# The opening of a two-layer decoder trunk, rebuilt: norm weights by rows, input first, squares by token, two weight tiles at once

### Which function is being tuned?

```python
def rms_norm(x, g):
    y = xf * lax.rsqrt(jnp.mean(xf * xf, axis=-1, keepdims=True) + NORM_EPS)
    return (y * g.astype(jnp.float32)).astype(x.dtype)

def fox_attention(h, w_in, b_f, w_out):
    proj = h @ w_in                      # 1024 x (3*1024 + 16)
    q, k, v = ...                        # 16 heads of 64 each
    log_f = jax.nn.log_sigmoid((proj[..., 3 * hd_all:] + b_f).astype(jnp.float32))
    c = jnp.cumsum(log_f, axis=1).transpose(0, 2, 1)
    ...
    s = jnp.einsum('bhqd,bhkd->bhqk', q_blk, kt)
    s = s + c_blk[..., None] - c[:, :, None, :]
    ...                                  # causal mask, softmax, times v
    return o @ w_out

for i in range(DEPTH):
    h = rms_norm(x, norm_pre_mix[i])
    h = fox_attention(...) if i == 0 else swa_sink_attention(...)
    x = x + rms_norm(h, norm_post_mix[i])
    h = squared_relu_mlp(rms_norm(x, norm_pre_ffn[i]), mlp_w_up[i], mlp_w_down[i])
    x = x + rms_norm(h, norm_post_ffn[i])
```

### What was edited?

The norm weights are loaded as rows (64 rows of 128) and transposed by one TensorE instruction. The loads of x come before that of the first weight tile. ScalarE sums the squares of each token of each landed part of x, which gives one column for 128 tokens; the root is made on 128 x 4 values and spread over the partitions by a product of ones and a diagonal matrix. `h_hi` and `h_lo` are read from PSUM, and the copies to `xT` are moved. The first two weight tiles are multiplied together, the second three steps behind. The loads of the gate bias and the sinks go from ScalarE's queue to GpSimd's.

```diff
@@ -54,7 +54,8 @@
 RING = 4
 RAW = 2
 MLP_AHEAD = 2
-FIRST_SPLITS = (3, 6)
+FIRST = 2
+LAG = 3
 AHEAD = RING - 1
 
 F_CHUNK = 16
...
@@ -200,7 +203,9 @@
         mix = [bank(f"mix{i}") for i in range(2)]
 
         out_banks = acc + logit + trans + mix
-        x_banks = [mix[0], acc[0], acc[1], mix[1], logit[0], logit[1], trans[0], trans[1]]
+        x_banks = acc + mix + logit + trans
+        gain_rows = tmp[0:8 * KT, 3, 0:P]
+        x_squares = tmp[:, 1:3, :].rearrange("p a t -> p (a t)")
 
         c_dram = nc.dram_tensor("c_scratch", (HEADS, 2, SEQ), F32R).ap()
 
...
@@ -315,10 +325,10 @@
 
             w_in = fox_w_in[0]
 
-            load(W_FOX, w_in[:, FOX_IN - P:FOX_IN])
             xr = x.rearrange("a (b p) d -> p (a b) d", p=P)
             for b in range(NB):
                 sp.dma_start(x_in[:, b, :], xr[:, b, :]).then_inc(x_landed[b], 16)
+            load(W_FOX, w_in[:, FOX_IN - P:FOX_IN])
             for p in range(PAIRS):
                 for j in range(3):
                     load(W_FOX + 1 + 3 * p + j, w_in[:, j * QD + p * P:j * QD + (p + 1) * P])
...
@@ -393,7 +403,11 @@
             pool.wait_ge(const_done, 1)
 
+            with nc.allow_non_contiguous_dma(reason="small vector, one value a partition"):
+                pool.dma_start(b_f[P - HEADS:P, :], fox_b_f.rearrange("a h -> h a")).then_inc(small_landed, 16)
+            pool.dma_start(sinks[:, :], swa_sinks.broadcast_to([P, HEADS])).then_inc(small_landed, 16)
             pool.wait_ge(xt_ready, KT)
+            pool.wait_ge(x_ssq_done, NB)
             pool.dma_start(rope[2].bitcast(I32), positions.broadcast_to([P, SEQ])).then_inc(pos_landed, 16)
 
...
@@ -502,25 +516,23 @@
             def of(t):
                 return lambda k: t[:, k, :]
 
-            def stat(norm, k):
-
-                pe.wait_ge(sq_done, norm * KT + k + 1)
-                nc.tensor.matmul(mix[norm % 2][:, :], ones[:, :], tmp[:, k % 2, :], start=(k == 0),
-                                 stop=(k == KT - 1)).then_inc(stat_done, 1)
-
             def post_stat(norm):
 
                 pe.wait_ge(ssq_done, (norm // 2 + 1) * (KT - 2))
                 nc.tensor.matmul(mix[norm % 2][:, :], ones[:, :], rstd[:, :], start=True,
                                  stop=False).then_inc(stat_done, 1)
-                pe.wait_ge(sq_done, (norm + 1) * KT)
+                pe.wait_ge(sq_done, norm * KT)
                 nc.tensor.matmul(mix[norm % 2][:, :], ones[:, :], tmp[:, (KT - 1) % 2, :], start=False,
                                  stop=True).then_inc(stat_done, 1)
 
             pe.wait_ge(ident_done, 1)
+            pe.wait_ge(gain_landed, 64)
+            nc.tensor.transpose(trans[1][:, 0:8 * KT], gain_rows, ident[0:8 * KT, 0:8 * KT]).then_inc(gain_t, 1)
             for b in range(NB):
                 pe.wait_ge(x_landed[b], 16)
                 for k in range(KT):
+                    if b == 0 and k == KT - 1:
+                        pe.wait_ge(gain_done, 1)
                     mm = nc.tensor.transpose(x_banks[k][:, b * P:(b + 1) * P], x_in[:, b, k * P:(k + 1) * P],
                                              ident[:, :])
                     if b == NB - 1:
...
@@ -547,13 +557,35 @@
                         mm = project(n + i, g + i, of(h_hi), of(h_lo), k, k + 1, starts=False)
                         if k == KT - 1:
                             finish(mm)
-                if norm > 0:
-                    x_stat(norm)
-
-            pe.wait_ge(x_done, 3)
-            first_tiles(W_FOX, G_FOX, 0, 1)
+                x_stat(norm)
+
+            def spread_root():
+
+                pe.wait_ge(diag_done, 1)
+                pe.wait_ge(x_done, 3)
+                for b in range(NB):
+                    mm = nc.tensor.matmul(mix[0][:, b * P:(b + 1) * P], ones[:, :], tmp[:, 0, b * P:(b + 1) * P],
+                                          start=True, stop=True)
+                mm.then_inc(spread_done, 1)
+
+            pe.wait_ge(x_done, FIRST)
+            for step in range(KT + LAG):
+                for i in range(FIRST):
+                    k = step - LAG * i
+                    if not 0 <= k < KT:
+                        continue
+                    if i == 0:
+                        pe.wait_ge(h_done, max(k + 1, FIRST))
+                    if k == 0:
+                        pe.wait_ge(wlo_done, W_FOX + i + 1)
+                    mm = project(W_FOX + i, G_FOX + i, of(h_hi), of(h_lo), k, k + 1, starts=False)
+                    if k == KT - 1:
+                        finish(mm)
+                if step == KT - 1:
+                    spread_root()
             pe.wait_ge(const_done, 1)
+            pe.wait_ge(x_done, 4)
             nc.tensor.transpose(mix[1][:, 0:1], freq_row[0:1, :], ident[0:1, 0:1]).then_inc(freq_t, 1)
 
@@ -646,7 +678,7 @@
 
-            steps(0, 3 * KT + 6)
+            steps((FIRST - 1) * KT, (4 - FIRST) * KT + 6)
             fox_logits(0, 0)
             fox_logits(0, 1)
             steps(3 * KT + 6, 2)
...
@@ -902,27 +929,40 @@
                     nc.scalar.activation(h_hi[:, k, :], xT[:, k, :], ACT.Copy,
                                          scale=gains[:, kind, layer, k:k + 1]).then_inc(hh_done, 1)
                     squares(norm, k, xT[:, k, :], x_done, i * KT + k + 1)
-                    if k in splits:
-                        split(1 + splits.index(k))
                 for i in range(ahead):
                     split(n + i)
                 root(norm)
 
             nc.scalar.preload_act_table_set("natural_log_exp_and_others")
-            with nc.allow_non_contiguous_dma(reason="small vectors, feature-major"):
-                for i, g in enumerate((norm_pre_mix, norm_post_mix, norm_pre_ffn, norm_post_ffn)):
-                    for layer in range(2):
-                        sc.dma_start(gains[:, i, layer, :], g[layer].rearrange("(k p) -> p k", p=P)).then_inc(
-                            gain0_landed if i == layer == 0 else small_landed, 16)
-                sc.wait_ge(ident_done, 1)
-                sc.dma_start(b_f[P - HEADS:P, :], fox_b_f.rearrange("a h -> h a")).then_inc(small_landed, 16)
-            sc.dma_start(sinks[:, :], swa_sinks.broadcast_to([P, HEADS])).then_inc(small_landed, 16)
-            split(0)
+            for i, g in enumerate((norm_pre_mix, norm_post_mix, norm_pre_ffn, norm_post_ffn)):
+                sc.dma_start(gain_rows[2 * KT * i:2 * KT * (i + 1), :],
+                             g.rearrange("l (k p) -> (l k) p", p=P)).then_inc(gain_landed, 16)
+            for b in range(NB):
+                sc.wait_ge(x_landed[b], 16)
+                if b:
+                    sc.wait_ge(x_ssq_done, b)
+                nc.scalar.activation(x_squares, x_in[:, b, :], ACT.Square,
+                                     accum_out=x_ssq[:, b:b + 1]).then_inc(x_ssq_done, 1)
             sc.wait_ge(const_done, 1)
             nc.scalar.activation(ident_r[:, :], ident[:, :], ACT.Copy)
             nc.scalar.activation(masks[:, :], mask_src, ACT.Copy).then_inc(mask_done, 1)
-            sc.wait_ge(gain0_landed, 16)
-            pre_tiles(0, 0, 0, W_FOX + AHEAD, 1, FIRST_SPLITS)
+            sc.wait_ge(gain_done, 1)
+            for k in range(KT):
+                sc.wait_ge(xt_ready, k + 1)
+                nc.scalar.activation(h_hi[:, k, :], x_banks[k][:, :], ACT.Copy,
+                                     scale=gains[:, 0, 0, k:k + 1]).then_inc(hh_done, 1)
+                if k == 1:
+                    split(W_FOX)
+                elif k == 4:
+                    split(W_FOX + 1)
+            sc.wait_ge(x_ssq_done, NB)
+            sc.wait_ge(eps_set, 1)
+            nc.scalar.activation(x_root[:, 0, :], x_ssq[:, :], ACT.Ln, scale=1.0 / D,
+                                 bias=eps[:, 0:1]).then_inc(r0_step, 1)
+            sc.wait_ge(r0_step, 1)
+            nc.scalar.activation(x_root[:, 0, :], x_root[:, 0, :], ACT.Exp, scale=-0.5).then_inc(r0_step, 1)
+            split(W_FOX + 2)
+            split(W_FOX + AHEAD)
 
             gate_rows = slice(P - 32, P)
...
@@ -1484,22 +1524,53 @@
                     nc.vector.tensor_scalar(quarter, quarter, pi, -pi, ALU.min, ALU.max).then_inc(angle_done, 1)
 
             nc.vector.memset(eps[:, :], EPS).then_inc(eps_set, 1)
-            split(0)
+            ve.wait_ge(gain_t, 1)
+            nc.vector.tensor_copy(gains[:, :, :, :].rearrange("p a l k -> p (a l k)"),
+                                  trans[1][:, 0:8 * KT]).then_inc(gain_done, 1)
+
+            def keep_x(k):
+
+                if k == KT - 2:
+                    ve.wait_ge(mask_done, 1)
+                nc.vector.tensor_copy(xT[:, k, :], x_banks[k][:, :]).then_inc(x_done, 1)
+
+            def spread_root():
+
+                ve.wait_ge(r0_step, 2)
+                m, e = x_root[:, 1, :], x_root[:, 0, :]
+                own(nc.vector.tensor_scalar(m, x_ssq[:, :], -0.5 / D, -0.5 * EPS, ALU.mult, ALU.add))
+                own(nc.vector.tensor_tensor(m, m, e, ALU.mult))
```

(64 more changed lines are left out.)

### What did one profiled run look like?

One profiled execution on the slowest core, in us unless ns is written; L12 is line 12 of the kernel. 1 busy time (PEld: TensorE's weight loads), 2 busy tenths in 40 slices (PEclk: granted clock), 3 DMA queues, 4 the chain that ended last, 5 costly groups with the idle time before them and its releaser, 6 DMA issues.

```text
span 1274.1 us, 15424 instructions
## 1 busy us (share of the span) xinstructions
PE 1187.7 (93%) x5545; PEld 970.8 (76%) x5545; DVE 696.6 (55%) x1014; ACT 528.4 (41%) x947; POOL 100.5 (8%) x201
## 2 busy tenths in 40 slices
PE   5999999997999999999995889798799999999998
PEld 3778888775688888888883668676588888888887
DVE  3777777755864223444337778854864322444333
ACT  3455555633453212333223678853444211333212
POOL 4111111000300000000002013200300000000000
PEclk8999999999999999999998989999899999999999
DMA  6333333212143333333331133313133333333312
GB/s 142 86 84 75 86 74 84 67 53 80 34 116 106 108 90 92 99 99 99 95 90 29 50 83 99 84 34 99 33 100 113 101 99 89 93 99 100 99 49 66
DMA packets 205605, 107.63 MB, mean 84 GB/s; under 512 B 13777, under 2 KB 201169, under 8 KB 205553
## 3 DMA queue, kind: packets, MB, share of 16 engines
q1 hardware_dynamic: 190960, 98.05, 26.5%
q0 software_dynamic: 6096, 8.86, 3.2%
q10 hardware_dynamic: 8496, 0.04, 0.4%
HBM read 96.38 MB, written 2.16 MB: 77 GB/s over the span
## 4 chain that ended last, share of the span: by engine, by line
PE 78%; DVE 12%; ACT 7%; issue 2%; ACTq 1%; DVEq 0%
PE acc L492 14%; PE acc L493 14%; PE acc L494 14%; PE logit L494 9%; PE logit L493 9%; PE logit L492 9%; PE mix L627 3%; ACT yT L1124 2%; DVE h_lo L1237 2%; DVE tmp L1226 2%; DVE w_lo L1198 1%; PE trans L603 1%; DVE xT L1232 1%; ACTq L915 1%; DVE pt_lo L1324 1%
## 5 line engine op out<-in xcount | busy, mean ns | idle before, releaser
L1198 DVE TENSOR_TENSOR w_lo<-w_raw,w_hi 128x1024 fp32r<-128x1024 f32 x179 | 219.3, 1225 | 191.2 <-ACT w_hi L866 187.4
L866 ACT ACTIVATE w_hi<-w_raw 128x1024 fp32r<-128x1024 f32 x179 | 187.8, 1050 | 197.1 <-PE acc L494 93.9
L492 PE MATMUL acc<-h_hi,w_hi 128*128 128x512 f32 x536 | 223.7, 417 | 35.7 <-DVE h_lo L1237 32.9
L493 PE MATMUL acc<-h_lo,w_hi 128*128 128x512 f32 x536 | 212.6, 397 | 0.0
L494 PE MATMUL acc<-h_hi,w_lo 128*128 128x512 f32 x536 | 212.0, 395 | 0.0
L492 PEld LDWEIGHTS acc<-h_hi,w_hi 128*128 128x128 f32 x536 | 102.7, 192 | 68.3 <-DVE h_lo L1237 44.7
L492 PE MATMUL acc<-act,w_hi 128*128 128x512 f32 x384 | 150.8, 393 | 1.5 <-DVE act L1336 1.3
L494 PE MATMUL acc<-act,w_lo 128*128 128x512 f32 x384 | 149.6, 390 | 0.0
L493 PE MATMUL acc<-act,w_hi 128*128 128x512 f32 x384 | 149.5, 389 | 0.0
L494 PEld LDWEIGHTS acc<-h_hi,w_lo 128*128 128x128 f32 x536 | 102.5, 191 | 23.0
L1040 ACT ACTIVATE act<-tmp 128x512 f32 (+1 forms) x64 | 40.5, 633 | 189.7 <-DVE tmp L1425 189.7
(11 more groups left out here) (219 smaller groups left out, 1734.8 us busy)
## 6 DMA issues: line engine op xcount, KB each, us to landing
w_raw<-in_mlp_w_up_dram SPq DMA_DIRECT2D x64, 512.0 KB, 4.0
w_raw<-in_mlp_w_down_dram SPq DMA_DIRECT2D x64, 512.0 KB, 3.6
w_raw<-in_fox_w_in_dram SPq DMA_DIRECT2D x25, 512.0 KB, 3.8
act<-act POOLq DMA_DIRECT2D x52, 128.0 KB, 2.5
w_raw<-in_swa_w_in_dram SPq DMA_DIRECT2D x10, 512.0 KB, 4.0
w_raw<-in_fox_w_out_dram SPq DMA_DIRECT2D x8, 512.0 KB, 3.6
w_raw<-in_swa_w_out_dram SPq DMA_DIRECT2D x8, 512.0 KB, 4.1
yT<-in_x_dram SPq DMA_DIRECT2D x4, 512.0 KB, 6.6
```

What stands on the lines that cost most here:

```text
L492: nc.tensor.matmul(a[:, :], w_hi[:, s, k, :], rhs_hi(k), start=first and k == 0, stop=False)
L493: nc.tensor.matmul(a[:, :], w_hi[:, s, k, :], rhs_lo(k), start=False, stop=False)
L866: nc.scalar.activation(w_hi[:, n % RING, :, :], w_raw[:, n % RAW, :, :], ACT.Copy).then_inc(whi_done, 1)
L1198: nc.vector.tensor_tensor(w_lo[:, n % RING, :, :], w_raw[:, n % RAW, :, :], f32(w_hi[:, n % RING, :, :]), ALU.subtract).then_inc(wlo_done, 1)
```

### How long did it take before?

| | |
|---|---|
| Time, median of 3 runs | 1278.08 us (1276.99 to 1278.34) |
| Span of the profiled execution | 1274.1 us (its own device time is not given apart) |
| TensorE busy | 1187.7 us, 93% of the span |
| VectorE, ScalarE busy | 696.6 us (55%), 528.4 us (41%) |
| TensorE, ScalarE busy in the first 1/40 of the span | 5 and 3 tenths |
| Mean granted clock of TensorE | 0.980 of full speed |
| Four loads of x, 512 KB each, issue to landing | 6.6 us |

### What was expected?

The prediction took TensorE to bound the kernel except in its opening, which waits on a serial chain through ScalarE's queue. Gate chain 7.5 us and products 8.3 us earlier left about 7.7 us: 1270.4 us, range 1267.6 to 1273.6.

### What happened to the run time?

The edit saved 0.65% of the run time.

The changed kernel takes 1269.19 us (median of 4 runs, 1267.74 to 1270.25) against 1277.62 us before (4 runs): the ratio is 0.9935, 95% interval 0.9924 to 0.9947, that is 8.4 us faster. Its profiled execution took 1270.25 us, with a span of 1268.3 us; the other three had spans of 1267.4, 1267.0 and 1266.0 us. It is the slowest of the four. The profile before has a span of 1274.1 us, and device time exceeds the span by 1.7 to 2.1 us in the other profiles: by that it belongs to an execution of about 1276 us (an estimate), shorter than all four that were timed. So the two profiles lie only 5.8 us apart, and the medians 8.4.

A forecast was written before the change was run, and what follows sets the result against it.

The forecast's parts named there:

- The removed issuing and the start of the products: Opening: without the column loads in ScalarE's queue, TensorE's products start at 17.3 us, 3.5 earlier.
- The first two tiles without statistics: Tiles 0 and 1: 16 steps, 11 us, plus 3 for the lower clock; end near 31.5 us, against 43.4.
- The gates behind root, split and copies, and the stall: VectorE's work after the spreading product (29.6 us) puts gates at 34.4; TensorE stalls 3.6, starts tile 2 near 35.1.
- What the logits wait for: After the opening: gate chain 7.5 us earlier, products 8.3; logits need both, so about 7.7 us reach the end.
- a way to the other side: New stall before tile 2 drops the clock for 20 us of products, 13 us more: 1283 us; chance of slower 0.02.

### Why was the prediction right, and where it was off?

The time was forecast as 1270.4 us (1267.6 to 1273.6) and was 1269.2 us, 8.4 us faster than before. "The gates" are VectorE's operations on the forget gates; the first of them reads the product of the first weight tile (tile 0).

**The main cause.** The opening hands over to the rest of the kernel through VectorE's first gate operation, and the change starts that earlier: 41.93 us before, 35.71 and 33.91 us in two profiles of the changed kernel. In all eight profiles of this study, of six kernels, the first long wait of TensorE behind the opening came 36.64 to 36.67 us after that operation. The larger part of the gain is that ScalarE's queue no longer issues the norm weights column by column: 8320 packets, whose issuing held the queue for 13 us, against 128. That part alone, put into the kernel before, starts the gates at 37.2 us, 4.8 us earlier, in both its profiles; the kernel was 7.8 us faster on one chip and 4.8 us on another. The rest of the change without that part started the gates at 41.78 us and took 1277.46 us against 1277.06. With both, the kernel beats the one with the rows alone by 3.3 us on the chip that ran both, and its gates start 3.3 us earlier there.

**The removed issuing and the start of the products.** Forecast: products from 17.3 us. They started at 18.6 us in the first profile and 17.8 in the second. Loads and squares were on time, even early: ScalarE had squares and masks done by 10.9 us, where I had 12.6. What I left out is that the transposes of x stand behind the transpose of the norm weights, whose rows landed at 7.8 us, while the first part of x was being squared at 4.15 us. ScalarE waited 2.98 us for the transposes and began its first rounding at 13.9 us, 1.3 us later than I had it. From there to the first product 4.7 us passed, as forecast. The operations that I listed for that stretch (two roundings, two low parts, two copies, a split) add up to 5.7 us; the second rounding ran beside a copy and cost nothing.

**The first two tiles without statistics.** Forecast: 14.2 us from the first product to the end of both. Measured: 14.6 us (18.61 to 33.19). The sum is right and two of its terms are not. I charged 3 us for the lower clock level from a stretch of 17 us at granted clock 0.88, which by its own figures loses 2.0 us. Here 5.5 us at 0.50 lost about 2.7. The product that spreads the root took 0.9 us between the tiles, and this sum had no term for it.

**The gates behind root, split and copies, and the stall.** Forecast: gates at 34.4 us, and TensorE idle for 3.6 us before the third tile (tile 2), which needs the accumulator that the first gate operation frees. Measured: 35.7 and 33.9 us, and 3.1 us in both profiles. The mechanism is right: a copy, a split, four copies and a small operation stand between the spread root and the gates, as in the trace. The 1.3 us by which the first profile is late are those of the first rounding.

**What the logits wait for.** I said that the first logits need both the gates and the products, set the products' 8.3 us beside the gates' 7.5 us and took about 7.7. This is the step that failed, though it cost little: of two things that both must arrive, the later one sets the time, and here those are the gates, whose distance to the next long wait did not change with the products. I also named a way to the other side: that the stall drops the clock to 1.2 GHz for 20 us of products, for 1283 us. The clock did fall behind the stall, with 16 matmuls in 8 us at a granted clock of 0.79. It rose again after some 3.5 us and not after 20, and the next long wait did not move by it: with four copies moved so that the stall was 0.8 us and the granted clock stayed at 1.00, that wait still stood 36.64 us behind the gates, against 36.65. So this way to be slower was priced on an engine that had slack there.

**How much of the closeness is luck.** Some of it. I had the gates 7.5 us earlier; the first profile has 6.2 and the second 8.0, and the timed gains are 8.4 and 8.2 us. Executions of these kernels differ by up to 2.1 us behind the opening, so that the forecast came within 1.2 us does not confirm its terms; only the comparison with the trace, term by term, can.

**What the pairing of the tiles did.** The prediction gave it no term. Multiplying the tiles one after the other, with one constant changed, started the gates at 30.9 us and took 1267.2 us, 9.9 us less than the kernel before on the same chip. The four copies ahead of the wait gave 31.1 us and 1267.4 us. Both were run on another chip than the changed kernel, so that they are better than it is read from the gates and not from the 2 us between the medians.

**What stays open.** The part of the rows in the gain is 4.8 us by the gates and 4.8 or 7.8 us by the timed runs. Between the first gate operation and the last norm's root the eight profiles differ by up to 2.1 us (1216.4 to 1218.5 us) without following the opening. For the rows alone that goes with the mean granted clock, 0.984 or 0.980; but the kernel before took 1216.5 us there at 0.980, so the mean clock by itself does not explain it. What makes an execution take one or the other wasn't tried. Nor were the other parts of the change (the loads of x first, the squares by token) run one by one: only their sum is known, 3.3 us on one chip.

### What carries over to other kernels?

When a queue issues a load with one element per packet, look at what stands behind it in that queue: the cost was not bytes (0.04 MB) but the 13 us during which ScalarE could not do its first piece of work. Then ask what comes next: of those 13 us only 4.8 reached the gates, because the transposes were the next to be waited for. When an opening has several engines in flight, find the one operation through which it hands over, by checking that a late wait keeps its distance from it in two profiles, and price every move by that operation; a stall elsewhere, even with a lower clock behind it, may be free. And place small copies where the engine waits anyway, ahead of the wait and not behind it.

### What did the runs show of the hardware?

The eight loads of norm weights by columns, 4 KB each, held ScalarE's queue from 0.78 to 14.4 us; a pair of them took 6.68 us while x was loading, another 1.22 us. Four loads by rows of 8 KB took 0.41 to 0.44 us of issuing each, and landed 2.5 to 5.6 us after issue, the last at 7.8 us.

TensorE's clock makes the same opening differ between executions. In two profiles of the changed kernel the transposes of x began at 8.2 and 8.0 us; pairs of them followed each other every 0.43 us until 13.81 us in one and until 11.93 us in the other, and every 0.22 us by the end. The clock column of the profile reads 1.00 in that stretch, so that this was the lower level and then the higher is read from the pace alone. The first copy out of PSUM came at 14.72 or 13.88 us. The clock fell within 2 us of the restart of the products after a stall of 3.1 us (granted clock 0.72 from 36 to 42 us in both profiles), and did not fall after waits of 0.6 and 0.8 us. The Trainium skill, in "TensorE: Matmul & The Clock Gate", section "What's actually happening", says that the same kernel has a different number of slow matmuls from run to run; the two profiles agree, 1.9 us apart at the switch.
